# Writing the final norm to four idle tiles, and fetching the next x ahead of the output stores

## The chip, the cores and the metric

The kernel runs on the 8 cores of one Trainium2 chip. Each core takes two of the 16 sequences, and the cores exchange nothing. The metric is the device time of one execution in microseconds, which is that of the slowest core.

## What is computed

One layer of a decoder, float32 in and out, 16 sequences of 2048 tokens and 1024 channels, with 16 meta tokens ahead of each sequence. The reference, cut to its frame:

```python
h = jnp.concatenate([meta, x], axis=1)
u = rms_norm(h, norm_mix_g[l]) @ w_in[l]
c_val, c_gate, q, k, v, g, gate_lr = jnp.split(u, split_idx, axis=-1)
y_conv = conv_group(c_val, c_gate, conv_w[l], conv_b[l], conv_ln_g[l], conv_ln_b[l])
y_gla = gla_group(q, k, v, g, gate_lr, gla_w_gate2[l], gla_gate_b[l], gla_norm_g[l])
h = h + jnp.concatenate([y_conv, y_gla], axis=-1) @ w_out[l]
h = h + swiglu(rms_norm(h, norm_ffn_g[l]), w_ffn_gate[l], w_ffn_up[l], w_ffn_down[l])
y = rms_norm(h, norm_final_g)
return y[:, N_META:]
```

The first half (norm, input projection, convolution, gated linear attention, output projection) is called the mixer here, the SwiGLU half the FFN. The last `rms_norm` is the final norm.

## The kernel before

A core's 4096 tokens are cut into 8 blocks of 512. The residual stream of a block lies in four state tiles `h[s][0..3]` of 128 tokens by 1024 channels in float32, and there are two such sets, `s` = 0 and 1, used by the blocks in turn. While TensorE works on the FFN of block b in set b % 2, it takes in between the mixer of block b+1 in the other set. So at the boundary between two blocks one set is finished: its final norm is made, it is stored, and the x of the block after next in line for that set is fetched into it.

The FFN of a block is 22 steps of gate and up (`gu`): each multiplies the normed state `x2T` with one 128-channel slice of a gate tile and one of an up tile, 8 matmuls each, into `ps0` to `ps3`. Two steps share one pair of weight tiles. The weight tiles are streamed from HBM (`wsc`, bf16) through the eight tiles `wring0` to `wring7`, 512 KB each: two pairs of them in turn for the FFN, the other four for the mixer. A tile is loaded again as soon as TensorE has made its last use of it. SyncE issues these loads in order, and also the 16 copies `rep<-vT` that lay out the input of the convolution. GpSimd issues the output stores and the x fetches, besides a few small operations of its own.

The mixer of a block starts with the norm of its four x tiles (ScalarE squares and sums a tile, L627; VectorE makes the inverse root in six small steps, L595 to L602, and the product `xn_tm`, L639). TensorE transposes each normed tile (L652), and the input projections (`xT` with `wring`) follow, then `wgl` and `wg2` for the decay (L775, L782), whose exponent goes into the tile `spb` (L785).

Nobody writes out the order of the instructions. Every operation is recorded with what it reads and writes, a rank (its place in the plan) and a cost. A planner then plays the program with these costs, a rate and a latency for the transfers, and on each engine takes the ready operation of lowest rank. So an operation whose input is planned to be there earlier moves forward on its engine. The argument `extra` adds to a transfer's planned latency, `rank` sets another place in the plan. At run time each engine goes through its list in that order and waits for semaphores. What one operation must wait for is found from the tiles: a writer waits for all earlier readers and writers of its tile.

The final norm in `final` (L1400) writes each state tile onto itself, the store to `out` (L1403) reads it, and the x fetch into the same tile (L687) can be issued only when this store has landed. All eight transfers stand in GpSimd's list, the four stores first.

Of the kernel before, what the change touches and what calls it, by code (L numbers as in the profile page):

```python
# [7 lines left out]
F32 = mybir.dt.float32  # L8
# [3 lines left out]
ALU = mybir.AluOpType  # L12
# [9 lines left out]
NT = 4  # L22
# [75 lines left out]
class Prog:  # L98
# [7 lines left out]

    def add(self, eng, fn, R=(), W=(), dkey=None, after=(), rank=None, extra=0.0):
        op = Op(eng, fn, dkey is not None, dkey)
        op.extra = extra
        deps = {}  # L110
        for b in R:
            if b.lw is not None:
# [13 lines left out]
        op.deps = list(deps.values())  # L126
        for b in R:
            b.rd.append(op)
# [128 lines left out]
def build_program(nseq, seqlen):  # L257
# [21 lines left out]
    out = nc.dram_tensor("out", [ntok, D], F32, kind="ExternalOutput").ap()  # L279
# [3 lines left out]
    with es:  # L283
# [3 lines left out]
        h = [[sb(f"h{s_}_{t}", [128, D]) for t in range(NT)] for s_ in range(2)]  # L287
# [3 lines left out]
        yT = sb("yT", [128, KC, T], BF16)  # L291
# [3 lines left out]
        spb = sb("spb", [128, 2, T])  # L295
        csb = sb("csb", [128, 2, T])
# [25 lines left out]
        gfin = sb("gfin", [128, D])  # L322
# [40 lines left out]
        def build(wseq):  # L363

            P = Prog()
            Bh = [[Buf(f"h{s_}_{t}") for t in range(NT)] for s_ in range(2)]
            Bxn = [Buf(f"xn{i}") for i in range(3)]
            Bst = [Buf(f"st{i}") for i in range(2 * NT)]
            Bstf = Buf("stf")
# [4 lines left out]
            ByTc = [Buf(f"yTc{c}") for c in range(4)]  # L374
            ByTg = [Buf(f"yTg{t}") for t in range(NT)]
# [6 lines left out]
            Bsp = [Buf(f"sp{hp}") for hp in range(2)]  # L382
            Bcs = Buf("cs")
# [21 lines left out]
            x2f = x2T[:].rearrange("p k n -> p (k n)")  # L405
            stage = [(x2f[:, t * D:(t + 1) * D], Buf(f"stage{t}")) for t in range(NT)]
            Bpre = Buf("pre")
            Bfin = []
            Bwsc = [Buf(f"wsc{i}") for i in range(N_WT)]
            Bps = [Buf(f"ps{i}", psum=True) for i in range(8)]  # L410
# [108 lines left out]
            Bgain = {}  # L519
# [4 lines left out]
            for gt, nm in ((gmix, "gm"), (gffn, "gf"), (gfin, "gl")):  # L524
# [9 lines left out]
                        W=[Bh[0][t]], dkey=f"x0_{t}", extra=(2.0, 3.0, 6.0, 9.0)[t]) for t in range(NT)]  # L534
# [10 lines left out]
            if wseq is not None:  # L545
                for i, sl in enumerate(FIRST[:10]):
# [15 lines left out]
                  R=[Brs], W=[Brs])  # L562
            for s_ in range(4):
                P.add("dve", lambda e, s_=s_: e.tensor_copy(out=id4[s_ * 32:(s_ + 1) * 32, :],
                                                            in_=identf[s_ * 32:(s_ + 1) * 32, s_ * 32:(s_ + 1) * 32]),
                      R=[Bid], W=[Bc2(0)])
# [99 lines left out]
            def mixer(hs, row0, first, meta, load, front=False):  # L666
# [16 lines left out]
                @unit(0.1)  # L683
                def _():
                    if load:
                        for t in range(NT):
                            P.add("sp" if front else "pool", lambda e, t=t: e.dma_start(  # L687
                                out=h[hs][t][:], in_=xin[row0 + t * 128:row0 + (t + 1) * 128, :]),
                                W=[Bh[hs][t]], dkey=f"x1_{t}" if front else f"h{hs}_{t}", after=[P.all[pace[0]]] if front else (),
                                rank=0.0 if front else None, extra=10.0 if front else 0.0)  # L690
                    if first and not meta:
                        P.add("pool", lambda e: e.tensor_copy(out=U[:, 1], in_=S0[:]), R=[BS0], W=[BU[1]])
                        P.add("dve", lambda e: e.memset(clast[:], 1.0), W=[Bcl])
                        P.add("pool", lambda e: e.tensor_copy(out=vT[:, :, 0:32], in_=hist0[:]), R=[Bhist0], W=Bhist)
                    for t in range(NT if front else 1):
                        xni[t] = norm(h[hs][t], Bh[hs][t], gmix, t, stage[t] if front else None, scrap=scrap(t))
# [591 lines left out]
            def ffn(hs, orow0, last):  # L1288
# [102 lines left out]
                def final():  # L1391
                    for t in range(NT):
                        i = nxt("xn", 2)
                        P.add("act", lambda e, t=t, i=i: e.activation(out=xn_tm[i][:], in_=h[hs][t][:], func=AF.Square,
                                                                      accum_out=stf[:, 0, t:t + 1]),
                              R=[Bh[hs][t]], W=[Bxn[i], Bstf])
                    y = rsq_row([stf[:, k, :] for k in range(6)], Bstf, 1.0 / D, RMS_EPS)
                    for t in range(NT):
                        ht, Bht = h[hs][t], Bh[hs][t]
                        P.add("dve", lambda e, t=t, ht=ht: e.scalar_tensor_tensor(out=ht[:], in0=ht[:], scalar=y[:, t:t + 1], in1=gfin[:],  # L1400
                                                                                  op0=ALU.mult, op1=ALU.mult),
                              R=[Bht, Bstf, Bgain[id(gfin)]], W=[Bht])
                        P.add("pool", lambda e, t=t, ht=ht: e.dma_start(out=out[orow0 + t * 128:orow0 + (t + 1) * 128, :], in_=ht[:]),  # L1403
                              R=[Bht], dkey=f"h{hs}_{t}")
                units.append((0.0, final))
                return units

# [17 lines left out]
            for b in range(nb):  # L1425
                f = ffn(b % 2, blocks[b][0], b == nb - 1)
# [7 lines left out]
                mode[0] = md  # L1434
                fn()
            P.rank = 1e9
            P.add("sp", None, W=Bh[0] + Bh[1] + Bwsc + Bfin)
            return P, order

        _, wseq = build(None)  # L1440
        P, _ = build(wseq)
        nc.model_us = P.schedule()
        P.finalize()
# [83 lines left out]
```

How the kernel before makes its waits and increments, by code:

```python
    def emit(self, eng_name, eng, esem, dsem):  # L212
        seen = {}
        for b in self.ops[eng_name]:
            waits = {}
            for a in b.deps:
                if not self._needs_wait(a, b):
                    continue
                if a.dma:
                    s, v = dsem[a.dkey], (self.dcount[a.dkey] if a.dkey.startswith("const") else a.dval)
                else:
                    s, v = esem[a.eng], a.ticket
                k = id(s)
                if k not in waits or waits[k][1] < v:
                    waits[k] = (s, v)
            for k, (s, v) in waits.items():
                if seen.get(k, 0) >= v:
                    continue
                seen[k] = v
                eng.wait_ge(s, v)
            if b.fn is None:
                continue
            ins = b.fn(eng)
            if b.dma:
                ins.then_inc(dsem[b.dkey], 16)
            elif b.sig:
                ins.then_inc(esem[eng_name], 1)
```

## Time and profile before

| what | value |
|---|---|
| median of 3 runs | 1537.0 us (1533.12 to 1546.17) |
| the profiled execution | 1545.81 us, its span 1544.3 us on core 1 |
| spans of the 8 cores | 1513.1 to 1544.3 us |
| TensorE busy on core 1 | 1475.4 us (96% of the span) |
| VectorE, ScalarE, GpSimd busy | 900.2, 565.3, 231.8 us |

The span runs from a core's first to its last instruction. The time of an execution is about 1.5 us more than the span of the slowest core. All cores run the same program on the same amount of data, so a difference between their spans is waiting.

### The profile page before, as it was taken

What the parts mean: (1) busy time and instruction counts of PE and PEld (TensorE: products, weight loads), DVE (VectorE), ACT (ScalarE), POOL (GpSimd) and SP (SyncE); (2) the same over time, 40 slices, a digit from 0 to 9 for tenths busy, and PEclk for the clock granted to TensorE, in tenths of its full rate; (3) what the DMA queues carried; (4) which work ended last, traced back from release to release, by engine and by line L of the source; (5) the groups of instructions that cost most, each with busy time, mean ns of one, the idle gap of its engine ahead of it and who ended that gap; (6) DMA issues with size and microseconds to landing.
All of it is one profiled execution on the core that took longest, in us unless ns stands there. A gap on an engine that the chain in (4) does not pass through costs nothing.

```text
span 1544.3 us, 26362 instructions; the slowest of 8 cores (1513.1 to 1544.3 us)
## 1 busy us (share of the span) xinstructions
PE 1475.4 (96%) x8258; PEld 688.7 (45%) x8258; DVE 900.2 (58%) x1821; ACT 565.3 (37%) x880; POOL 231.8 (15%) x327
## 2 busy tenths in 40 slices
PE   4978999989999999999999989999999999999998
PEld 2433444434444444444444444444444444444443
DVE  6654455257655685555855567654766567655532
ACT  4465422134523344233442335322352234523113
POOL 2241421110420104000030002201031010300000
PEclk9989999999999999999999999999999999999999
DMA  9999589988676853357633765447554474444652
GB/s 184 258 214 223 153 170 199 199 270 215 173 193 190 246 180 124 123 191 218 180 110 123 227 196 160 131 152 241 160 160 137 151 245 145 147 149 150 207 158 99
DMA packets 79943, 276.08 MB, mean 179 GB/s; under 512 B 10928, under 2 KB 11312, under 8 KB 79808
## 3 DMA queue, kind: packets, MB, share of 16 engines
q1 hardware_dynamic: 55440, 188.79, 39.6%
q0 software_dynamic: 23184, 83.96, 22.9%
q10 hardware_dynamic: 1184, 1.65, 0.4%
q8 instruction: 70, 1.15, 0.3%
q14 instruction: 65, 0.53, 0.1%
HBM read 249.45 MB, written 41.94 MB: 189 GB/s over the span
## 4 chain that ended last, share of the span: by engine, by line
PE 82%; DMA 9%; issue 3%; SPq 2%; DVE 2%; ACT 2%; DVEq 0%; POOL 0%; ACTq 0%; POOLq 0%
PE ps L661 55%; PE ps L1326 17%; DMA wring<-wsc 4%; PE ps L923 3%; DMA h<-xin 2%; SPq L826 2%; PE ps L652 2%; PE ps L1358 1%; DMA h<-wpack 1%; DMA out<-h 1%; PE ps L782 1%; PE ps L1228 0%; DMA rep<-vT 0%; PE ps L948 0%; PE ps L951 0%
## 5 line engine op out<-in xcount | busy, mean ns | idle before, releaser
L661 PE MATMUL ps<-x2T,wring 128*128 128x512 bf16 x2752 | 619.4, 381 | 9.6 <-DMA wring<-wsc 8.6
L661 PEld LDWEIGHTS ps<-x2T,wring 128*128 128x128 bf16 x2752 | 265.4, 98 | 336.9 <-issue 33.2
L1326 PE MATMUL ps<-wring,actT 128*128 128x512 bf16 x1320 | 297.1, 379 | 3.1 <-DVE actT L1307 2.0
L1304 ACT ACTIVATE ftmp<-ps 128x512 f32<-128x512 f32 x176 | 104.2, 595 | 289.7 <-PE ps L661 260.9
L1305 DVE SCALAR_TENSOR_TENSOR ftmp<-ftmp,ps 128x512 f32<-128x512 f32 x176 | 119.9, 684 | 153.6 <-ACT ftmp L1304 152.0
L1326 PEld LDWEIGHTS ps<-wring,actT 128*128 128x128 bf16 x1320 | 127.7, 98 | 151.4 <-issue 4.0
L661 PE MATMUL ps<-xT,wring 128*128 128x512 bf16 x736 | 165.6, 382 | 1.9 <-ACT xT L655 1.3
L1307 DVE SCALAR_TENSOR_TENSOR actT<-ftmp,ps 128x512 bf16<-128x512 f32 x176 | 119.9, 684 | 43.3 <-PE ps L661 39.3
L759 DVE SCALAR_TENSOR_TENSOR rep<-vT,wtap,rep 128x512 f32<-128x512 bf16 x180 | 134.4, 747 | 9.7 <-DVE acf L882 0.4
L661 PE MATMUL ps<-wring,yT 128*128 128x512 bf16 x512 | 116.5, 379 | 0.0
L661 PEld LDWEIGHTS ps<-xT,wring 128*128 128x128 bf16 x736 | 72.0, 98 | 89.9 <-issue 6.5
L661 PE MATMUL ps<-wring,xT 128*128 128x512 bf16 x448 | 107.2, 386 | 3.8 <-DMA wring<-wsc 3.8
L627 ACT ACTIVATE xn_tm<-h 128x1024 bf16<-128x1024 f32 x60 | 63.2, 1054 | 75.3 <-DMA h<-xin 40.3
L1271 DVE TENSOR_TENSOR h<-h,ps 128x512 f32<-128x512 f32 x64 | 43.8, 685 | 62.9 <-PE ps L661 62.0
L1335 DVE TENSOR_TENSOR h<-h,ps 128x512 f32<-128x512 f32 x60 | 38.4, 680 | 67.8 <-PE ps L1326 67.8
L655 ACT ACTIVATE x2T<-ps 128x1024 bf16<-128x1024 bf16 x32 | 32.6, 1023 | 121.8 <-PE ps L652 121.8
L1403 POOL DMA_DIRECT2D out<-h x28 | 15.3, 545 | 404.7 <-DVE h L1400 399.4
L661 PEld LDWEIGHTS ps<-wring,yT 128*128 128x128 bf16 x512 | 49.3, 98 | 58.2 <-issue 0.8
L661 PEld LDWEIGHTS ps<-wring,xT 128*128 128x128 bf16 x448 | 43.6, 99 | 57.9 <-issue 10.9
L652 PE MATMUL ps<-ident,xn_tm 128*128 128x128 bf16 x488 | 38.5, 225 | 31.6 <-DVE xn_tm L639 18.5
L1139 POOL TENSOR_TENSOR Rbd<-U,acf 64x256 bf16<-64x256 f32 x64 | 45.1, 704 | 131.2 <-PE ps L661 51.3
L923 PE MATMUL ps<-rep,wcv 128*32 128x512 bf16 x832 | 51.2, 396 | 4.7 <-DMA rep<-vT 4.7
(211 smaller groups left out, 1351.5 us busy)
## 6 DMA issues: line engine op xcount, KB each, us to landing
wring<-wsc SPq DMA_DIRECT2D x320, 512.0 KB, 4.5
wring<-wpack POOLq DMA_DIRECT2D x50, 512.0 KB, 8.5
wsc<-wring POOLq DMA_DIRECT2D x38, 512.0 KB, 7.8
out<-h POOLq DMA_DIRECT2D x28, 512.0 KB, 7.1
h<-xin POOLq DMA_DIRECT2D x24, 512.0 KB, 11.6
rep<-vT SPq DMA_DIRECT2D x96, 102.0 KB, 2.2
h<-xin SPq DMA_DIRECT2D x8, 512.0 KB, 12.0
actT<-wpack POOLq DMA_DIRECT2D x6, 512.0 KB, 24.2
```

Of the source, the lines that this page charges most:

```text
L627: P.add("act", lambda e: e.activation(out=xn, in_=ht[:], func=AF.Square, accum_out=stt[:, 0:1]), R=[Bht], W=[Bx, Bs_])
L652: ins = e.transpose(out=ptb[:, kc, :], in_=xn[:, kc * 128:(kc + 1) * 128], identity=ident[:])
L661: ins = e.matmul(pt_ap, lhsT=lhs(kc), rhs=rhs(kc), start=(kc == 0), stop=(kc == KC - 1))
L759: P.add("dve", lambda e: e.scalar_tensor_tensor(out=y, in0=src, scalar=wtap[:, c, k:k + 1], in1=y, op0=ALU.mult, op1=ALU.add), R=[BvT[c], ...
L923: ins = e.matmul(pcv[g * 32:(g + 1) * 32, :], lhsT=wcv[:, c, g, a, :], rhs=rep[:, g, c, 4 * a:4 * a + T], start=(a == 0), stop=(a == 7))
L1139: P.add("pool", lambda e, t=t, hh=hh, rows=rows, c_=c_: e.tensor_tensor(out=Rbd[rows, t, :, hh, :], in0=U[rows, c_, :, :], in1=acf[rows, : ...
L1271: P.add("dve", lambda e, hh_=hh_, pt=pt: e.tensor_tensor(out=hh_, in0=hh_, in1=pt[:], op=ALU.add), R=[Bpt, Bh[hs][t]], W=[Bh[hs][t]])
L1304: P.add("act", lambda e: e.activation(out=th[:], in_=pg[:], func=AF.Tanh, scale=0.5), R=[Bpg], W=[Bth])
L1305: P.add("dve", lambda e: e.scalar_tensor_tensor(out=th[:], in0=th[:], scalar=1.0, in1=pg[:], op0=ALU.add, op1=ALU.mult), R=[Bpg, Bth], W=[ ...
L1307: P.add("dve", lambda e: e.scalar_tensor_tensor(out=actT[:, j, :], in0=th[:], scalar=0.5, in1=pu[:], op0=ALU.mult, op1=ALU.mult), R=[Bpu, ...
L1326: ins = e.matmul(ps[t][:], lhsT=actT[:, j, t * 128:(t + 1) * 128], rhs=wd3[:, j - 4 * s_, :], start=(j == 0), stop=(j == NJ - 1))
L1335: P.add("dve", lambda e, t=t, hh_=hh_: e.tensor_tensor(out=hh_, in0=hh_, in1=ps[t][:], op=ALU.add), R=[Bps[t], Bh[hs][t]], W=[Bh[hs][t]])
```

## The change

The final norm of a block (all but the last, whose tail is another function) no longer writes onto the state tiles but into four other places of 128 by 1024 float32: `spb`, `csb`, and the two halves of `yT`. The stores read these. The state tiles are then free for the next x as soon as the norm has read them. The four stores get a rank 40 places later and wait for the last of the four norms, which puts them behind the x fetches in GpSimd's list. The planner is told that these fetches take 4 us longer.

```diff
+            flat = [yT[:, 4 * i:4 * i + 4, :].rearrange("p a n -> p (a n)").bitcast(F32) for i in range(2)]
+            ohome = [(spb[:].rearrange("p a n -> p (a n)"), Bsp), (csb[:].rearrange("p a n -> p (a n)"), [Bcs]),
+                     (flat[0], ByTc), (flat[1], ByTg)]
...
-                                rank=0.0 if front else None, extra=10.0 if front else 0.0)
+                                rank=0.0 if front else None, extra=10.0 if front else 4.0)
...
-                        P.add("dve", lambda e, t=t, ht=ht: e.scalar_tensor_tensor(out=ht[:], in0=ht[:], scalar=y[:, t:t + 1], in1=gfin[:],
-                                                                                  op0=ALU.mult, op1=ALU.mult),
-                              R=[Bht, Bstf, Bgain[id(gfin)]], W=[Bht])
-                        P.add("pool", lambda e, t=t, ht=ht: e.dma_start(out=out[orow0 + t * 128:orow0 + (t + 1) * 128, :], in_=ht[:]),
-                              R=[Bht], dkey=f"h{hs}_{t}")
+                        P.add("dve", lambda e, t=t, ht=ht: e.scalar_tensor_tensor(out=ohome[t][0], in0=ht[:], scalar=y[:, t:t + 1],
+                                                                                  in1=gfin[:], op0=ALU.mult, op1=ALU.mult),
+                              R=[Bht, Bstf, Bgain[id(gfin)]], W=ohome[t][1])
+                    normed = P.all[-1]
+                    for t in range(NT):
+                        P.add("pool", lambda e, t=t: e.dma_start(out=out[orow0 + t * 128:orow0 + (t + 1) * 128, :], in_=ohome[t][0]),
+                              R=ohome[t][1], dkey=f"out{t}", after=[normed], rank=P.rank + 40)
...
-            P.add("sp", None, W=Bh[0] + Bh[1] + Bwsc + Bfin)
+            P.add("sp", None, W=Bh[0] + Bh[1] + Bwsc + Bfin + Bsp + [Bcs] + ByTc + ByTg)
```

GpSimd's list at the second boundary (between blocks 1 and 2 of the FFN, around 505 us of the trace), before:

```order
L1403 DMA out<-h1_0 128x1024
L1403 DMA out<-h1_1 128x1024
L1403 DMA out<-h1_2 128x1024
L1403 DMA out<-h1_3 128x1024
L687 DMA h1_0<-xin 128x1024
L687 DMA h1_1<-xin 128x1024
L687 DMA h1_2<-xin 128x1024
L687 DMA h1_3<-xin 128x1024
L835 COPY vT<-vT 128x3x32
```

and of the changed kernel, with the fetches first (`out<-yT` stands twice, as x2):

```order
L690 DMA h1_0<-xin 128x1024
L690 DMA h1_1<-xin 128x1024
L690 DMA h1_2<-xin 128x1024
L690 DMA h1_3<-xin 128x1024
L1408 DMA out<-spb 128x1024
L1408 DMA out<-csb 128x1024
L1408 DMA out<-yT 128x1024 x2
L838 COPY vT<-vT 128x3x32
```

Eight transfers stand there as before, in the other order. The planner moves more than these. TensorE's list at the same boundary, before, from the fourth pair of gate and up weights (`wring2`, `wring3`) to the third transpose (L652):

```order
L661 MATMUL ps0<-x2T,wring2 128x512 x8
L661 MATMUL ps1<-x2T,wring3 128x512 x8
L661 MATMUL ps2<-x2T,wring2 128x512 x8
L661 MATMUL ps3<-x2T,wring3 128x512 x8
L661 MATMUL ps0<-x2T,wring0 128x512 x8
L652 MATMUL ps4<-ident,xn_tm1 128x128 x8
L661 MATMUL ps1<-x2T,wring1 128x512 x8
L661 MATMUL ps2<-x2T,wring0 128x512 x8
L652 MATMUL ps5<-ident,xn_tm0 128x128 x8
L661 MATMUL ps3<-x2T,wring1 128x512 x8
L661 MATMUL ps0<-x2T,wring2 128x512 x8
L652 MATMUL ps6<-ident,xn_tm1 128x128 x8
```

and of the changed kernel, the same stretch:

```order
L664 MATMUL ps0<-x2T,wring2 128x512 x8
L664 MATMUL ps1<-x2T,wring3 128x512 x8
L664 MATMUL ps2<-x2T,wring2 128x512 x8
L655 MATMUL ps4<-ident,xn_tm1 128x128 x8
L664 MATMUL ps3<-x2T,wring3 128x512 x8
L664 MATMUL ps0<-x2T,wring0 128x512 x8
L655 MATMUL ps5<-ident,xn_tm0 128x128 x8
L664 MATMUL ps1<-x2T,wring1 128x512 x8
L664 MATMUL ps2<-x2T,wring0 128x512 x8
L655 MATMUL ps6<-ident,xn_tm1 128x128 x8
L664 MATMUL ps3<-x2T,wring1 128x512 x8
L664 MATMUL ps0<-x2T,wring2 128x512 x8
```

Each transpose stands two groups of 8 matmuls earlier; 15 such groups of the FFN stand ahead of the first one, where there were 17. Two groups return behind the `wgl` matmuls, after the first projections.

SyncE's list ahead of and behind the 16 `rep` copies of that boundary, before (L826), from the load of the eighth pair of gate and up weights (`wring0`, `wring1`) on:

```order
L469 DMA wring0<-wsc 128x2048
L469 DMA wring1<-wsc 128x2048
L469 DMA wring6<-wsc 128x2048
L469 DMA wring7<-wsc 128x2048
L469 DMA wring4<-wsc 128x2048
L469 DMA wring5<-wsc 128x2048
L826 DMA rep<-vT 32x1632 x16
L469 DMA wring2<-wsc 128x2048
L469 DMA wring3<-wsc 128x2048
```

and of the changed kernel:

```order
L472 DMA wring6<-wsc 128x2048
L472 DMA wring7<-wsc 128x2048
L472 DMA wring4<-wsc 128x2048
L472 DMA wring5<-wsc 128x2048
L829 DMA rep<-vT 32x1632 x16
L472 DMA wring0<-wsc 128x2048
L472 DMA wring1<-wsc 128x2048
L472 DMA wring2<-wsc 128x2048
L472 DMA wring3<-wsc 128x2048
```

The load of that pair now stands behind the 16 copies.

## Rows read from the trace of the kernel before

**Rows 1.** Cores: span and mean granted TensorE clock.
```profile
core 1: 1544.3 us, clock 0.990
core 3: 1513.2 us, clock 0.995
core 6: 1538.6 us, clock 0.993
```

**Rows 2.** TensorE's waits on core 1: total us, times, longest us.
```profile
PE ps L652 <- DVE stn L600: 13.1, 6, 3.1
PE ps L661 <- DMA wring<-wsc: 12.4, 10, 3.8
```

**Rows 3.** TensorE's waits on core 6, same columns.
```profile
PE ps L661 <- DMA wring<-wsc: 15.0, 15, 3.1
...
PE ps L652 <- DVE stn L600: 7.9, 6, 2.1
```

**Rows 4.** Timeline of TensorE, core 1, 484 to 535 us: start, duration, work.
```profile
496.19 22.72 PE L661 MATMUL ps<-x2T,wring 128*128 128x512 bf16 x104
519.58 5.34 PE L661 MATMUL ps<-x2T,wring 128*128 128x512 bf16 x24 [0.67 <-DMA wring<-wsc]
525.47 1.89 PE L661 MATMUL ps<-x2T,wring 128*128 128x512 bf16 x8 [0.55 <-DMA wring<-wsc]
529.10 0.61 PE L652 MATMUL ps<-ident,xn_tm 128*128 128x128 bf16 x8 [1.75 <-DVE stn L600]
529.55 3.62 PE L661 MATMUL ps<-x2T,wring 128*128 128x512 bf16 x16
```

**Rows 5.** Timeline of GpSimd, core 1, the same stretch.
```profile
506.46 0.53 POOL L1403 DMA_DIRECT2D out<-h  x1 [29.03 <-DVE h L1400]
507.65 0.53 POOL L1403 DMA_DIRECT2D out<-h  x1 [0.67 <-DVE h L1400]
...
511.84 0.53 POOL L687 DMA_DIRECT2D h<-xin  x1 [1.27 <-DMA out<-h]
513.34 0.53 POOL L687 DMA_DIRECT2D h<-xin  x1 [0.97 <-DMA out<-h]
```

**Rows 6.** Timeline of ScalarE, the same stretch: the square of the second x tile.
```profile
525.97 1.06 ACT L627 ACTIVATE xn_tm<-h 128x1024 bf16<-128x1024 f32 x1 [3.20 <-DMA h<-xin]
```

**Rows 7.** Timeline of VectorE, the same stretch.
```profile
504.50 4.87 DVE L1400 SCALAR_TENSOR_TENSOR h<-h,stf,gfin 128x1024 f32<-128x1024 f32 x4
...
527.23 0.15 DVE L595 TENSOR_SCALAR stn<-stn 128x1 f32<-128x1 f32 x1 [3.01 <-ACT xn_tm L627]
```

**Rows 8.** Landing of the four x fetches (L687) issued from 506 to 522 us.
```profile
DMA to landing us min/median/max: 9.7/10.9/12.5
```

**Rows 9.** DMA of core 1, 505 to 535 us: queues (packets, MB, share), issues by line.
```profile
q0 software_dynamic: 1152, 4.19, 45.9%
q1 hardware_dynamic: 1051, 3.85, 41.7%
...
out<-h POOLq DMA_DIRECT2D x4, 512.0 KB, 6.9
```

**Rows 10.** Timeline of TensorE, core 1, 1078 to 1091 us (fifth boundary).
```profile
1084.90 5.30 PE L661 MATMUL ps<-x2T,wring 128*128 128x512 bf16 x16
```

**Rows 11.** Windows of core 1: busy us by engine, granted clock, DMA share, GB/s.
```profile
1084.90:1090.00 5.10, 5.10 (x19) 2.00 (x17) 4.30 (x13) 2.06 (x3) 0.00 (x0) 0.67 0.32 104
```

**Rows 12.** Landing of the two weight loads (L469) issued at 515.5 and 517.3 us.
```profile
DMA to landing us min/median/max: 9.6/10.3/11.1
```

**Rows 13.** Timeline of SyncE's queue, core 1, 556 to 575 us.
```profile
559.90 9.79 SPq L826 DMA_DIRECT2D rep<-vT  x16
569.85 4.16 SPq L469 DMA_DIRECT2D wring<-wsc  x4
```

**Rows 14.** Timeline of TensorE, core 1, 538 to 600 us: the eighth pair's first groups.
```profile
572.97 3.62 PE L661 MATMUL ps<-x2T,wring 128*128 128x512 bf16 x16
```

**Rows 15.** Timeline of ScalarE, core 1: first write to `spb` behind the boundary.
```profile
560.28 0.69 ACT L785 ACTIVATE spb<-ps,gb 128x512 f32<-128x512 f32 x1 [0.21 <-PE ps L782]
```

**Rows 16.** DMA issues of the whole span: count, KB each, median us to landing.
```profile
wring<-wsc SPq DMA_DIRECT2D x320, 512.0 KB, 4.5
...
actT<-wpack POOLq DMA_DIRECT2D x6, 512.0 KB, 24.2
```

## The prediction

> **What bounds the kernel now.** I read the cores first. All do the same work, yet core 3 ends at 1513.2 us and core 1, which sets the time, at 1544.3 us [rows 1]. The difference of 31 us is waiting, and TensorE's list of waits says for what. Six times, once at each boundary that has an x to fetch, core 1's first transpose waits for the norm of the new x: 13.1 us together. Ten times it waits for a streamed weight tile: 12.4 us [rows 2], of which I find 5.1 us at these six boundaries and the rest elsewhere. Core 6 divides its loss the other way, 7.9 us for x and 15.0 us for weights [rows 3].
>
> The timeline of one boundary shows the mechanism. The FFN begins at 496.19 us. Its 104 matmuls (13 groups of 8, 1.73 us a group) run through, then come two gaps of 0.67 and 0.55 us for weights and one of 1.75 us for x, and the first transpose starts at 529.10 us [rows 4]. The final norm runs from 504.50 us [rows 7]. The stores are issued from 506.46 us, the first two x fetches only at 511.84 and 513.34 us, when the first two stores have landed [rows 5], and x needs 9.7 to 12.5 us to land [rows 8]. The second x tile is there at about 525.9 us, and its square starts at 525.97 us [rows 6]. This is the one that counts: VectorE's list has the second tile's first small step (L595) ahead of the last step and the product of the first tile, so the first transpose waits for the second x. VectorE stood 3.01 us before that step [rows 7]. From the square to the transpose are 3.1 us.
>
> A third part of the loss hangs on the second. After the wait at the fifth boundary the next 16 matmuls took 5.30 us [rows 10], where others take 3.62 [rows 4], and the granted clock in that stretch was 0.67 [rows 11], so a part of it ran at the lower of the two levels. That is 1.7 us. I find it at three boundaries (713, 1085 and 1270 us): 5.0 us.
>
> **The change part by part.** The final norm itself costs what it did: four products of the same shape, 4.87 us together [rows 7], into other tiles. Its new waits are for earlier readers of `spb`, `csb` and `yT`; the last matmuls that read `yT` are over before 496 us, when the FFN begins, so they cost nothing. The next writer of `spb` is the exponent at 560.28 us [rows 15]. The store from `spb` is issued at about 512 us; even a landing of 24.2 us, the longest median in the trace [rows 16], leaves 24 us. That wait is hidden.
>
> *x comes earlier.* The fetch of the second x tile now waits for the second norm alone, as the second store did: 507.65 us instead of 513.34, 5.7 us earlier [rows 5]. Its landing I bound by the stores' 6.9 us, which now go behind it and had the queue's head before [rows 9], and by its own longest, 12.5 us [rows 8]: 514.6 to 520.2 us. I take 516, nearer to the stores, since nothing but the first x stands ahead of it. But TensorE also comes earlier to the transpose, since two groups (3.45 us) now stand behind it: at 523.0 us, which is 519.58 plus two groups [rows 4]. It needs x by 523.0 - 3.1 = 519.9 us. At 516 there are 4 us to spare, at the upper bound 0.3 us are missing. So the wait for x goes, with the lower clock behind it: 13.1 + 5.0 = 18.1 us of core 1.
>
> *Weights become the next that is late.* The two loads of the fifth pair, issued at 515.5 and 517.3 us, took 9.6 and 11.1 us [rows 12]: there at 525.1 and 528.4 us. In the new list TensorE reaches the second of these tiles after group 14 (523.0 us), a transpose of 0.45 us, two groups and a transpose: 527.4 us. It waits 1.0 us there, in place of the 0.55 us that it waited for the first tile: 0.5 us more. At the boundaries at 689 and 1059 us, whose weight gaps are now smaller or missing because x held TensorE up, the same sum gives 1.1 to 1.4 us. I take 0.8 us for each of the six, 4.8 us.
>
> *The eighth pair stands behind the copies.* The 16 copies hold SyncE's queue for 9.79 us [rows 13]. The projections that feed them come two groups earlier, so they end at about 566.4 us instead of 569.85 us, and with 4.5 us to land [rows 16] the first tile of the pair is there at 570.9 us. TensorE needs it at 572.97 us [rows 14]. So 2 us of cover are left and the price is nothing; it begins when the copies start over 2 us later against TensorE.
>
> *GpSimd's list* loses its four waits for stores. What follows the eight transfers there waits for the `rep` copies some 50 us later, so nothing comes earlier by it. SyncE's and ScalarE's lists carry the same operations.
>
> *A rule against it.* In the 30 us of the boundary the pool queue moved 4.19 MB and the weight queue 3.85 MB, with 45.9% and 41.7% of the DMA engines' time [rows 9]. The Trainium skill says in "DMA: Bandwidth & Descriptors", section "Queues, rings and completion order", that each DMA engine takes turns between the queues that have work, packet by packet. By that rule the order inside the pool queue gives the weights nothing: they get half as long as any of the eight transfers is open, which is the second rival; by the sum above they lose only 0.8 us.
>
> **The sum.** 18.1 - 4.8 = 13.3 us on core 1. Core 6 would come to about the same place by losing its 7.9 us for x: 1538.6 - 7.9 = 1530.7, against 1544.3 - 13.3 = 1531.0. Against the profiled execution's own 1545.8 us that is 1532.5. This execution lies 8.8 us over the median of 1537.0. If the median run lost that much less at its boundaries, where core 1 lost 13.1 + 5.1 + 5.0 = 23.2 us, then its gain shrinks in proportion to 13.3 x 14.4 / 23.2 = 8.3 us; if it lost less elsewhere, the gain stays 13.3. I take the middle, 11 us: 1526 us.
>
> **The rivals.** *First, the weights ease too.* x is off the queue by 520 us, and the stores that follow need nobody's wait. If weights land sooner beside stores than beside x, the boundary becomes that of core 3, which loses next to nothing there. The cap is all of the 23.2 us, 14.4 in the median run: 1537 - 20 = 1517. For it: core 3 shows that such a boundary exists. Against it: the pool queue carries the same 4.19 MB.
>
> *Second, weights take the place of x.* If the transfers of a boundary are the bound, TensorE that no longer waits for x waits for the weights behind it. For it: the two queues fill 87.6% of the DMA time [rows 9], and core 6 lost twice as much to weights as to x [rows 3]. Then only the clock's 5.0 us or less come back, and it is 1535 us. Against it: when the x of core 1 kept TensorE waiting longest, 3.1 us, no weight gap stood in that boundary.
>
> *Third, and on the other side, the burst slows the weights.* The changed kernel issues eight transfers in about 10 us, where four waited for landings before. If a deeper queue takes more than half, the loads of the fourth and fifth pairs land later. Up to 13.3 / 6 = 2.2 us later costs only the gain. From 4.8 us on (13.3 and 1% of the time, 15.4 us, over six boundaries) the kernel is over 1% slower; at 5 us it is 1537 + 30 - 13.3 = 1554 us. For it: loads in the crowded opening took 24.2 us [rows 16], 10.3 here [rows 12]. Against it: two to four pool transfers were open all through this stretch and the shares were still near half each [rows 9].
>
> *Fourth, x is late as before*, because it shares the DMA engines with the weights; with the transpose two groups earlier the upper bound above costs 0.3 us, so this too would be a gain, and I count it with the forecast.
>
> **How the numbers follow.** Forecast 0.54 (1526), first rival 0.20 (1517), second 0.18 (1535), third 0.08 (1554). A run of this kernel tells about 1% from no change: below 1521.6 us is faster, above 1552.4 slower. Of the forecast a quarter lies below 1521.6, since its gain may be 8 to 16 us and the runs before spread over 13 us: faster 0.20 + 0.14 = 0.34, slower 0.07, the same 0.59. The range takes in the first and the second rival with 3 us on either side and leaves the third out: 1514 to 1538.
>
> **What would show it.** Right, if the first transposes of core 1 and its like follow the matmuls without a wait for `stn`, x fetches are issued within 6 us of the norm's start, the clock behind the transposes is 1.0, and gaps for `wring` remain, 1 to 2 us at each boundary. Wrong, if the gaps for weights grow past 2.5 us (second and third rival), if a gap stands at the eighth pair behind the `rep` copies, or if the spread between cores 1 and 3 stays 31 us. The prediction is also wrong if the 31 us come from the opening: core 1's first final norm may already be late, and that the change doesn't touch.

## The result and the profile after

The changed kernel takes 0.9947 of the time of the kernel before, with a 95% interval of 0.9931 to 0.9963 (1533.5 us against 1540.8 us in the median of 19 and 14 runs on one chip; of 21 runs each, the slow ones, over 1.5% above the quickest of their kernel, are left out). That is a gain of half a per cent, 8 us of 1537. The forecast, 1526.0 of 1537.0, was a ratio of 0.9928, 11 us. The profiled execution went from 1545.8 to 1534.3 us: 11.5 us, where 13.3 were forecast.

First the cores after, span and clock, against [rows 1]:

```profile
core 0: 1526.9 us, clock 0.991
core 1: 1512.3 us, clock 0.995
core 2: 1515.7 us, clock 0.994
core 3: 1532.8 us, clock 0.991
core 4: 1509.6 us, clock 0.996
core 5: 1524.8 us, clock 0.994
core 6: 1528.6 us, clock 0.992
core 7: 1511.7 us, clock 0.995
```

Core 3 now sets the time, and the spread is 23 us in place of 31. TensorE's waits on core 3 from 330 to 1260 us, a stretch that holds the gaps of all six boundaries (us in total, times, longest):

```profile
PE ps L664 <- DMA wring<-wsc: 10.4, 6, 2.4
PE ps L664 <- DVE stn L598: 0.9, 1, 0.9
PE ps L664 <- ACT xn_tm L630: 0.2, 1, 0.2
```

No first transpose waits for `stn` any more: the 13.1 us of [rows 2] are gone. The wait for weights has doubled. In the kernel before, core 1 shows for 330 to 1290 us, which holds its six boundaries:

```profile
PE ps L661 <- DMA wring<-wsc: 5.1, 7, 1.4
PE ps L661 <- DVE stn L595: 0.8, 1, 0.8
```

Where the weights are late, the timeline of TensorE on core 3 shows, at the boundary that answers to [rows 4] (the FFN begins at 497.45 us, the final norm at 505.77):

```profile
497.45 21.00 PE L664 MATMUL ps<-x2T,wring 128*128 128x512 bf16 x96
519.38 1.89 PE L664 MATMUL ps<-x2T,wring 128*128 128x512 bf16 x8 [0.93 <-DVE stn L598]
523.38 3.61 PE L664 MATMUL ps<-x2T,wring 128*128 128x512 bf16 x16 [2.12 <-DMA wring<-wsc]
526.83 0.61 PE L655 MATMUL ps<-ident,xn_tm 128*128 128x128 bf16 x8
527.28 3.62 PE L664 MATMUL ps<-x2T,wring 128*128 128x512 bf16 x16
```

The gaps stand ahead of groups 13 and 14 (counted from 0), where the two tiles of the fourth pair are first used. The transpose follows its matmuls at once, and no gap comes behind it. The fourth pair is issued at 509.8 and 511.5 us; its landing, in us from issue, was

```profile
DMA to landing us min/median/max: 9.2/10.4/11.6
```

The second tile is there at 511.5 + 11.6 = 523.1 us, and the matmul starts at 523.38. The first is there at 519.0; the trace puts the gap of 0.93 us ahead of it down to a step of VectorE that ends at the same moment. TensorE comes to this tile 13 groups (22.5 us) into the FFN, and the tile is issued 14.1 us into it: what it takes beyond 8.4 us is waited for. On core 1 before, the same pair landed in 6.1 and 9.1 us, and that was the gap of 0.67 us in [rows 4]. In the mean of the six boundaries the second tile took 9.0 us on core 1 before and takes 10.4 on core 3 now. The fifth pair, the one of [rows 12], landed a little sooner than before (9.4 and 10.2 us). GpSimd's timeline on core 3 shows what is open beside the fourth pair:

```profile
507.80 0.53 POOL L690 DMA_DIRECT2D h<-xin  x1 [31.20 <-DVE spb L1403]
508.99 0.53 POOL L690 DMA_DIRECT2D h<-xin  x1 [0.66 <-issue]
510.17 0.53 POOL L690 DMA_DIRECT2D h<-xin  x1 [0.65 <-issue]
511.37 0.53 POOL L690 DMA_DIRECT2D h<-xin  x1 [0.67 <-DVE ftmp L1308]
512.03 0.54 POOL L1408 DMA_DIRECT2D out<-spb  x1
512.56 0.54 POOL L1408 DMA_DIRECT2D out<-csb  x1
513.09 1.05 POOL L1408 DMA_DIRECT2D out<-yT  x2
```

The second x goes out 3.2 us after the norm's start at 505.77 us, where it was 8.8 us in [rows 5] (513.34 against 504.50 us), the fourth after 5.6 us, and the stores right behind it. The x fetches need 5.9 to 12.2 us to land (9.7 to 12.5 in [rows 8]), the stores 14.3 to 18.8.

The lower clock has changed its place. It is gone behind the transposes, but two of the six boundaries show it behind a gap for weights: after 2.39 and 2.42 us of waiting the next 16 matmuls take 5.30 us (at 337 us) and 5.20 us (at 706 us), where the others take 3.62. The window of 704 to 711 us on core 3 (columns as in [rows 11]):

```profile
704.00:711.00 7.00, 4.58 (x15) 1.75 (x15) 3.43 (x11) 0.60 (x1) 0.00 (x0) 0.76 1.00 401
```

The granted clock there is 0.76, so part of the stretch ran at 1.2 GHz. Behind the 0.93 and 2.12 us of the second boundary it did not fall (1.00 from 521 to 534 us).

### The profile page after: what moved, and what is told of

Its sections match the earlier page's. It is cut to its first block, busy times and chain, and to the rows that moved or that the text cites. A ratio compares the mean times of both kernels' runs of the same rounds, so it can differ in the third digit from the quotient of the medians.

```text
span 1532.8 us, 26389 instructions; the slowest of 8 cores (1509.6 to 1532.8 us)
## 1 busy us (share of the span) xinstructions
PE 1472.5 (96%) x8258; PEld 688.2 (45%) x8258; DVE 897.3 (59%) x1821; ACT 563.9 (37%) x880; POOL 232.0 (15%) x327
## 4 chain that ended last, share of the span: by engine, by line
PE 87%; DMA 7%; SPq 2%; issue 1%; ACT 1%; DVE 1%; DVEq 0%; POOL 0%; ACTq 0%; POOLq 0%
PE ps L664 59%; PE ps L1329 18%; DMA wring<-wsc 5%; PE ps L926 3%; SPq L829 2%; PE ps L655 2%; DMA h<-wpack 1%; PE ps L1361 1%; PE ps L785 1%; DMA rep<-vT 1%; PE ps L1231 0%; PE ps L951 0%; PE ps L954 0%; PE ps L1196 0%; PE ps L1191 0%
## 5 line engine op out<-in xcount | busy, mean ns | idle before, releaser
L664 PE MATMUL ps<-x2T,wring 128*128 128x512 bf16 x2752 | 618.9, 380 | 13.3 <-DMA wring<-wsc 12.1
L1310 DVE SCALAR_TENSOR_TENSOR actT<-ftmp,ps 128x512 bf16<-128x512 f32 x176 | 119.9, 685 | 44.1 <-PE ps L664 41.4
L690 POOL DMA_DIRECT2D h<-xin x24 | 13.0, 542 | 334.0 <-DVE spb L1403 322.6
```

What stands on the lines that cost most here:

```text
L664: ins = e.matmul(pt_ap, lhsT=lhs(kc), rhs=rhs(kc), start=(kc == 0), stop=(kc == KC - 1))
L1310: P.add("dve", lambda e: e.scalar_tensor_tensor(out=actT[:, j, :], in0=th[:], scalar=0.5, in1=pu[:], op0=ALU.mult, op1=ALU.mult), R=[Bpu, ...
```

## The experiments

The theory after the result (A): x is in time, and what is left is the fourth pair, slowed by the stores that are now open beside it. The rivals: x alone slows it (B), the bytes of a boundary cost the same wherever they stand (C), or the planner's new place for the transposes matters (D). All ratios are to the kernel before, as the 0.9947 of the changed kernel is.

**The stores left out.**

```diff
-                    for t in range(NT):
-                        P.add("pool", lambda e, t=t: e.dma_start(out=out[orow0 + t * 128:orow0 + (t + 1) * 128, :], in_=ohome[t][0]),
-                              R=ohome[t][1], dkey=f"out{t}", after=[normed], rank=P.rank + 40)
```

> The 28 stores of the first seven blocks are left out, so their part of the output is not written; all else, and the order on the other engines, is that of the changed kernel. Theory A (the eight transfers of the pool queue that are open together slow the loads of the fourth pair of weight tiles, and TensorE's gaps for wring there are what is left of the loss): with four transfers the gaps of 1 to 2.4 us at the fourth pair shrink below 0.5 us on the slow core, some 9 us in all, ratio to the kernel before 0.989 (the changed kernel stands at 0.9947). Rival B (the x reads alone slow these loads; the stores are issued behind them and land later than the fourth pair anyway): the gaps stay, ratio 0.9945, within 0.002.

Measured: 0.9877 (0.9825 to 0.9930). On the slowest core three waits of 0.2 us each are all that is left between 330 and 1260 us. Rival B falls: x alone leaves the weights in time.

**The stores moved behind the fourth transpose.**

```diff
+            held = []
...
                         transp(xni[t], xT[:, :, t * 128:(t + 1) * 128], BxT[t])
...
+                        if t == NT - 1 and held:
+                            held.pop()([P.all[-2]])
...
-                    for t in range(NT):
-                        P.add("pool", lambda e, t=t: e.dma_start(out=out[orow0 + t * 128:orow0 + (t + 1) * 128, :], in_=ohome[t][0]),
-                              R=ohome[t][1], dkey=f"out{t}", after=[normed], rank=P.rank + 40)
+                    def stores(after):
+                        for t in range(NT):
+                            P.add("pool", lambda e, t=t: e.dma_start(out=out[orow0 + t * 128:orow0 + (t + 1) * 128, :], in_=ohome[t][0]),
+                                  R=ohome[t][1], dkey=f"out{t}", after=after)
+                    if orow0 + 2 * T < ntok:
+                        held.append(stores)
+                    else:
+                        stores([normed])
```

> The four stores of a block are issued behind the fourth transpose of the next mixer, about 20 us later than in the changed kernel; the order on TensorE, VectorE, ScalarE and SyncE is the same. Theory A: the fourth pair lands beside four x reads alone, its gaps fall as in the kernel without stores; the stores then share with the sixth and seventh pairs, which have more slack, ratio 0.989 to 0.991. Rival B (x reads alone): gaps at the fourth pair as in the changed kernel, ratio 0.9947. Rival C (the total moved in a boundary counts, wherever the stores stand): the gaps move to the sixth and seventh pairs, ratio 0.994 to 0.997.

Measured: 0.9876 (0.9833 to 0.9919), 1520.2 us in the median. It beats both kernels: by 1.2% the one before, by 0.7% (0.9876 / 0.9947) the changed one. TensorE on its slowest core, 7, runs through the boundary:

```profile
496.13 26.18 PE L665 MATMUL ps<-x2T,wring 128*128 128x512 bf16 x120
522.14 0.61 PE L656 MATMUL ps<-ident,xn_tm 128*128 128x128 bf16 x8
```

and its whole list of waits from 330 to 1260 us is one row:

```profile
PE ps L665 <- DVE stn L606: 0.2, 1, 0.2
```

The stores are issued from 535.24 us. Landing of the fourth pair, of the fifth, and of these stores, in this order:

```profile
DMA to landing us min/median/max: 6.9/7.5/8.0
...
DMA to landing us min/median/max: 4.3/4.3/4.4
...
DMA to landing us min/median/max: 3.5/4.7/5.8
```

So the stores took 14 to 19 us beside x and weights and 3.5 to 5.8 us a little later, and they took the weights' time with them. Rival C falls: the same bytes cost nothing 25 us later. The cores of this kernel still span 1503.1 to 1520.6 us, and that spread is there at the first boundary, where their FFNs begin at 297.6 to 315.0 us: it comes from the opening, which no edit here touches.

**Two of the four stores moved.** As above, with stores 0 and 1 issued at once and 2 and 3 held.

```diff
-                    def stores(after):
-                        for t in range(NT):
+                    def stores(after, ts=(2, 3), rank=None):
+                        for t in ts:
...
+                        stores([normed], (0, 1), P.rank + 40)
                         held.append(stores)
...
```

> Two of the four stores are issued as in the changed kernel, two behind the fourth transpose of the next mixer; all other orders as in the changed kernel. If the price goes with the bytes that are open beside the fourth pair: half of the gain of holding all stores, gaps at the fourth pair of 0.3 to 1.2 us on the slow core, ratio 0.990 to 0.9925. If it goes with the depth of the queue above some number of transfers: nearly all of the gain, ratio 0.987 to 0.989. If a single store is enough to slow the pair: ratio 0.993 to 0.995.

Measured: 0.9916 (0.9884 to 0.9948), a little under half of the way from the changed kernel to the one with all four held (0.9947 - 0.9916 of 0.9947 - 0.9876). The fourth pair landed in 8.6 and 9.8 us at the second boundary of its slowest core, where all four early stores gave up to 11.6 and none 8.0. The middle value is the one forecast for a price that goes with the bytes; the interval reaches into both of the other forecasts, so this run alone doesn't settle it. The landing points the same way: the second tile of the fourth pair takes 8.1 us with no early store, 8.7 with two and 9.3 with four, in the mean of all cores and the six boundaries.

**The stores held until the first transpose only.** All four, as in the first of these two diffs, with one line changed:

```diff
-                        if t == NT - 1 and held:
+                        if t == 0 and held:
```

> The stores are held until the first transpose of the next mixer, some 19 us after the start of the final norm: later than in the changed kernel (6 to 8 us), earlier than in the kernel whose stores stand behind the fourth transpose (31 us). The fourth pair of weight tiles has landed by then, the fifth has not. If only the overlap with the fourth pair costs something (theory A in its narrow form): no gaps, ratio 0.987 to 0.989. If the stores cost wherever a pair with little slack is on its way (theory A in its wide form): gaps of 1 to 2 us move to the fifth and sixth pairs, ratio 0.991 to 0.995.

Measured: 0.9894 (0.9840 to 0.9947). TensorE's waits on core 0, the slowest, from 330 to 1260 us:

```profile
PE ps L665 <- DVE stn L599: 1.9, 2, 1.0
PE ps L665 <- DMA wring<-wsc: 1.4, 1, 1.4
PE ps L665 <- DVE stn L604: 0.5, 1, 0.5
```

That is 3.8 us where the changed kernel has 11.5. (A row of 15 stops of up to 0.2 us, 2.4 us together, for which the trace names no cause, `issue`, is left out; some cores of the kernel before show one like it.) All 3.8 us stand at the fourth pair, ahead of this core's stores, and none at the fifth or sixth, where the wide form of A had put them. At the first boundary this pair took 9.4 and 11.1 us although none of the core's own stores was issued yet, which A doesn't explain. The middle value lies between the two forms of A and the interval holds both; what is clear is that a delay of 13 us brings most of what 25 us bring.

**The stores ahead of x.** The idle tiles stay; x waits for the last norm and for no landing.

```diff
+            lastn = []
...
-                                W=[Bh[hs][t]], dkey=f"x1_{t}" if front else f"h{hs}_{t}", after=[P.all[pace[0]]] if front else (),
+                                W=[Bh[hs][t]], dkey=f"x1_{t}" if front else f"h{hs}_{t}", after=[P.all[pace[0]]] if front else lastn,
...
-                    normed = P.all[-1]
+                    lastn[:] = [P.all[-1]]
...
-                              R=ohome[t][1], dkey=f"out{t}", after=[normed], rank=P.rank + 40)
+                              R=ohome[t][1], dkey=f"out{t}")
```

> The four idle tiles are kept, the stores stand ahead of the x fetches, and x waits for the last norm alone and for no landing. The planner then puts the first transpose four groups later on TensorE. If theory A holds whichever kind of transfer stands first, the loads of the fourth pair take as long as in the changed kernel and the gaps there stay near 1 to 2.4 us; x lands 3 to 5 us later than in the changed kernel, but the first transpose too stands later, so no wait for stn: ratio 0.993 to 0.996. If reads slow reads more than writes do (rival B), the fourth pair lands 1 to 2 us sooner and the gaps move to the fifth pair: ratio 0.990 to 0.995. If the order of x ahead of the stores is what brought the gain, the wait for stn is back: ratio 0.998 to 1.003.

Measured: 1.0009 (0.9973 to 1.0044): the gain is gone. The second x tile is there 16 to 23 us after the norm's start (7 to 13 in the changed kernel, all cores and boundaries). On core 3, the slowest, the fourth pair is quicker than on core 3 of the changed kernel (second tile 9.1 us against 10.4, mean of six boundaries) and the fifth slower (9.9 and 12.2 us against 8.1 and 9.2). TensorE's waits there from 330 to 1280 us:

```profile
PE ps L665 <- DMA wring<-wsc: 10.2, 13, 2.6
PE ps L665 <- DVE stn L606: 7.4, 3, 2.7
PE ps L665 <- DVE stn L604: 2.1, 1, 2.1
```

**The same with TensorE's order of the changed kernel**: the planner's figure `extra` at -4.0 in place of 4.0.

> As in the kernel with the stores ahead of the x fetches, but with the planner's figure at -4, so that TensorE's order is that of the changed kernel to the row. What differs from the changed kernel is the order in the pool queue (stores ahead of x) and the place of the small steps of the norm of x on VectorE and ScalarE. If x ahead of the stores is what brought the gain: x lands some 4 us later, the first transposes wait 2 to 4 us for stn in each boundary, ratio 1.000 to 1.008. If the earlier kernel with the stores first lost only because the planner put its transposes later: the ratio is that of the changed kernel, 0.993 to 0.996.

Measured: 1.0124 (1.0072 to 1.0177), worse than forecast. x lands 9.6 to 13.9 us after its issue at 518.51 us, as expected, but the price is more than a late transpose. The planner believed x to be early and put its small steps ahead of evictions. Core 6, VectorE:

```profile
529.50 0.15 DVE L599 TENSOR_SCALAR stn<-stn 128x1 f32<-128x1 f32 x1 [7.16 <-ACT xn_tm L631]
...
530.20 0.69 DVE L1309 SCALAR_TENSOR_TENSOR ftmp<-ftmp,ps 128x512 f32<-128x512 f32 x1
```

The profiled execution, 1546.6 us, was the quickest of its series (1558.5 us in the median), so its rows show less than the whole loss. VectorE stands 7.16 us at the head of its list for x, the evictions of `ps` wait behind it, and so TensorE waits in the middle of its matmuls, not at the transpose:

```profile
PE ps L665 <- DVE stn L606: 13.1, 6, 3.6
PE ps L656 <- DVE stn L604: 5.2, 6, 1.1
```

So the idle tiles alone bring nothing: in both kernels with the stores ahead x is late and the gain is gone. The order inside the pool queue, x ahead of the stores, is what brings the gain of the change. How much each of the two loses hangs on where the planner put the steps that wait for x.

**The planner's figure.** `extra` at 8.0, and in a second kernel at 0.0.

```diff
-                                rank=0.0 if front else None, extra=10.0 if front else 4.0)
+                                rank=0.0 if front else None, extra=10.0 if front else 8.0)
```

> The DMAs are those of the changed kernel; only the planner's figure for the delay of x is 8 in place of 4, which puts two more groups of matmuls ahead of the first transpose on TensorE (136 matmuls in place of 120). Theory A: x has slack there and the gaps stand at the fourth pair, which lies ahead of the transposes in either order: ratio 0.994 to 0.996, gaps at the fourth pair unchanged. Rival D (the transpose as placed in the changed kernel still costs something, or stands where it hides a weight load): a gap moves to the fifth or sixth pair or vanishes, ratio different by over 0.002 from 0.9947.

> The changed kernel with the planner's figure for x back at 0: the first transposes stand behind 104 matmuls in place of 120, all DMAs in the order of the changed kernel. TensorE comes there some 14 us after the start of the norm, the second x can be normed at 15 to 16 us. If x is the one that is late then: a wait for stn of 1 to 2 us returns, and it covers the gap for the fourth pair, which TensorE needs at the same place: ratio 0.993 to 0.997. If the planner's figure brought a good part of the gain: 0.998 or more. If the fourth pair alone sets the end, nothing changes: 0.994 to 0.996, with wring gaps as in the changed kernel.

Measured: 0.9957 (0.9925 to 0.9989) and 0.9936 (0.9909 to 0.9963). Both intervals hold the changed kernel's 0.9947, so the place of the transposes, 104, 120 or 136 matmuls into the FFN, decides nothing that can be measured; rival D falls. With 0.0 the wait for x that I expected doesn't come back as a row of its own on core 6, the slowest (330 to 1260 us):

```profile
PE ps L664 <- DMA wring<-wsc: 3.7, 3, 2.1
PE ps L664 <- issue: 2.4, 15, 0.2
PE ps L664 <- ACT xn_tm L630: 2.2, 2, 1.8
```

The 1.8 us of the last row, too, end when the first tile of a fourth pair has just landed (1246.3 us; the matmul starts at 1246.65).

**Stores late and the planner's figure at 0.0 together.**

> Both edits that helped or did no harm together: stores behind the fourth transpose, planner's figure for x at 0, so that the first transposes stand behind 104 matmuls. With the stores out of the stretch neither x nor the fourth pair is late, and the planner's figure has nothing left to win: ratio 0.986 to 0.989, as with the stores moved alone. If x is too late for the earlier place: a wait for stn or xn_tm of about 1 us in each boundary, ratio 0.990 to 0.993.

Measured: 0.9867 (0.9847 to 0.9887), the same as with the stores moved alone. One wait of 0.2 us is left on its slowest core between 330 and 1260 us.

**The stores in a third queue.**

```diff
-                        P.add("pool", lambda e, t=t: e.dma_start(out=out[orow0 + t * 128:orow0 + (t + 1) * 128, :], in_=ohome[t][0]),
+                        P.add("act", lambda e, t=t: e.dma_start(out=out[orow0 + t * 128:orow0 + (t + 1) * 128, :], in_=ohome[t][0]),
```

> The stores go out from ScalarE's queue in place of GpSimd's, at the same time (about 6 us after the start of the final norm); x fetches and TensorE's order as in the changed kernel. If the queues share the DMA engines in turns, three queues are open beside the fourth pair in place of two: its loads come later by 2 to 4 us more, gaps of 3 to 5 us on the slow core, ratio 0.999 to 1.008. If it is the bytes that are open in the stretch that count, whichever queue they stand in: gaps as in the changed kernel, ratio 0.993 to 0.997. ScalarE's own time for the four issues can add up to 2 us at a boundary where the transposes' evictions wait for it.

Measured: 0.9980 (0.9964 to 0.9997), between the two forecasts: dearer than the changed kernel, cheaper than was estimated from turns of three queues. On core 5, the slowest, the fourth pair lands in 8.7 and 11.1 us, no later than on core 3 of the changed kernel, while the stores land in 9.5 to 17.3 us instead of 14.3 to 18.8. What is new is that the quick cores lose as well. Core 0 (1514.5 us) from 320 to 1245 us:

```profile
PE ps L664 <- DMA wring<-wsc: 6.5, 4, 1.8
PE ps L664 <- DVE stn L598: 0.9, 1, 0.9
```

and core 1 of the changed kernel in the same stretch:

```profile
PE ps L664 <- DMA wring<-wsc: 1.0, 1, 1.0
```

In the mean of the six boundaries the second tile of the fourth pair takes 9.7 to 10.9 us on the eight cores; the changed kernel has four at 8.6 to 8.7. Every gap on core 5 ends as a tile of the fourth pair lands, so ScalarE's own time for the four issues doesn't show. So the bytes alone don't set the price: stores in a queue of their own land sooner and take more from the weights than the same stores behind x. The queues of core 0 between 501.4 and 504.9 us, 18 to 21.5 us into its FFN (packets, MB, share of the DMA engines' time; q1 is the weights', q0 GpSimd's, q10 ScalarE's):

```profile
q10 hardware_dynamic: 125, 0.49, 34.2%
q0 software_dynamic: 138, 0.48, 34.1%
q1 hardware_dynamic: 127, 0.48, 33.9%
```

These thirds agree with the rule in the Trainium skill, "DMA: Bandwidth & Descriptors", section "Queues, rings and completion order", that each DMA engine takes turns between the queues with work. The third queue costs 0.3% of the time here (0.9980 against 0.9947).

## Why the prediction was right and wrong

**The norm into other tiles costs nothing.** Right: the four products stand at 505.77 to 510.6 us back to back, and no wait for `spb`, `csb` or `yT` shows.

**x comes in time, and the clock behind it returns.** Right as a step. The second fetch goes out 5.6 us earlier against the norm (8.8 to 3.2), 5.7 were forecast, and its x was to land 11.5 us after the norm's start (516 us against 504.50). The square of the second tile on core 3 now waits for nothing, 11.6 to 12.6 us after the norm's start with that of the first:

```profile
517.37 1.05 ACT L630 ACTIVATE xn_tm<-h 128x1024 bf16<-128x1024 f32 x1
...
518.41 1.05 ACT L630 ACTIVATE xn_tm<-h 128x1024 bf16<-128x1024 f32 x1
```

The 13.1 us are gone, and so is the lower clock behind them. What the step didn't see is that the clock can fall behind the next wait as well: 3.3 us of it (5.30 + 5.20 - 2 x 3.62) stand behind gaps for weights now.

**Weights become the next that is late, 4.8 us.** This is the step that failed, in its place and its size. I carried the landing times of before over to the changed kernel and looked for the tile that TensorE would then reach too early. That gave the second tile of the fifth pair. The landing times changed: the second tile of the fourth pair went from 9.1 to 11.6 us at the second boundary and from 9.0 to 10.4 in the mean of six, at the point where TensorE had had 0.67 us of gap already. At the boundaries core 1 before lost 5.1 + 0.8 us in gaps among the matmuls; core 3 after loses 10.4 + 0.9 + 0.2 us and the 3.3 us of clock, 14.8 in all. The term measured 8.9 us, not 4.8. Of these 8.9 us, 5.6 are gaps, only 0.8 more than the sum had, though at another pair: that this size came near is chance. The other 3.3 are the lower clock behind the gaps, which the sum put at nothing without a reason.

With 8.9 the sum is 18.1 - 8.9 = 9.2 us at the boundaries. From the FFN of the first boundary to that of the last core 1 before took 1110.2 us (312.85 to 1423.04), core 3 after 1099.7 (312.30 to 1412.04): 10.5 us less, of which 1.3 are not accounted for. The remaining 1.0 us of the 11.5 lie ahead of this stretch and behind it.

**The eighth pair behind the copies costs nothing.** Right: 

```profile
557.64 9.80 SPq L829 DMA_DIRECT2D rep<-vT  x16
567.59 15.99 SPq L472 DMA_DIRECT2D wring<-wsc  x8
```

and TensorE shows no gap from 562 to 584 us.

**The rule on turns between queues.** I set this rule, which the prediction quotes from the Trainium skill, "DMA: Bandwidth & Descriptors", section "Queues, rings and completion order", aside by the sum. Its shares are there: 18 to 21.5 us into the FFN the pool queue and the weight queue had 50.4% and 44.1% of the DMA engines' time on core 3 of the changed kernel and 54.3% and 45.5% on core 7 of the one with the stores moved away, and three queues had a third each. But the weights did not lose by their share: on core 3 all transfers together were slower, as the last section shows.

**The rivals.** Against the first rival I had written that the pool queue carries the same 4.19 MB; the bytes are the same, but they stand at another moment, and moving them on by 25 us brought more than that rival's reason hoped for in a boundary: no gap at all. Its 20 us are not worked out; the cap beside them was 23.2 us, or 14.4 in the median run. An argument against the second rival was misread: the boundary that was to have no weight gap has one of 0.78 us at 1079.47 us, which the trace lists under a step of VectorE and which ends when the first tile of the fifth pair has just landed (1069.9 + 9.2 = 1079.1 us). The third rival had the effect, a burst behind which the fourth pair lands later, by 2.5 us at the second boundary (9.1 to 11.6) instead of the 4.8 from which it would have decided the sign; only the fourth pair was slowed. Its reason, a deeper queue that takes more than half, is not what the shares show.

**The median.** Two figures stood for the gain of the median run, 8.3 and 13.3 us, and I took the middle, 11. The measured ratio gives 8, so the lower one was near; since the sum behind it was 4 us too high, that is no proof of the scaling. The three runs that the forecast started from, 1537.0 us in the median, lie low in their longer series, which has 1540.8. Of the 7.5 us between the forecast of 1526 and the 1533.5 us measured, 3.8 are this start and 3.7 the smaller gain (7.3 us from 1540.8 instead of 11).

**What would have made it wrong.** Gaps for weights over 2.5 us were named; the longest is 2.42, but at the second boundary two add up to 3.05, so that sign was there at one place. And the spread does come in part from the opening: with no gaps left at any boundary, 1503.1 to 1520.6 us remain.

## What to carry to other kernels

When transfers are moved earlier, work out anew when the weights beside them land, and what the clock does behind a gap: the landing times of the trace before are not those of the kernel after. Put the reads that someone waits for at the head of the queue, and hold stores that nobody waits for until the crowded stretch is over; here that was worth more (0.7%) than the change itself (0.5%). Find that stretch from landing times: 4.3 us for a tile in quiet, 9 to 12 us in the crowd.

## What the runs showed of the hardware that was not expected

After the change cores 0 and 1, 2 and 3, 4 and 5, 6 and 7 each split into one at 1510 to 1516 us and one at 1525 to 1533. The one that reached its first final norm later is the slow one (319.2 against 313.3 us, 320.7 against 316.6, 320.5 against 309.5, 323.1 against 313.6), so 4 to 11 us of the split are there before the first boundary. The rest comes at the boundaries.

At the second one the fourth pair of core 3, the later of its two, lands in 9.2 and 11.6 us, and that of core 1, the earlier of its two, in 6.6 and 8.7 us with the same transfers open. In the mean of six boundaries the second tile takes 9.6 to 10.4 us on the four later cores and 8.6 to 8.7 on the four earlier ones (9.8 to 10.4 and 8.2 to 8.8 in the kernels with the planner's figure at 8.0 and 0.0); with the stores moved behind the fourth transpose it takes 7.8 to 8.3 us on all eight.

It is not the share of the weight queue that differs, but what all transfers of a core move together. From 18 to 21.5 us into the FFN at the second boundary, core 3 of the changed kernel (515.4 to 518.9 us) and core 7 with the stores moved (514.1 to 517.6 us), columns as in [rows 9]:

```profile
q0 software_dynamic: 105, 0.41, 50.4%
q1 hardware_dynamic: 116, 0.41, 44.1%
...
q0 software_dynamic: 204, 0.73, 54.3%
q1 hardware_dynamic: 166, 0.60, 45.5%
```

The engines are busy in both, and move 0.82 MB in the one and 1.33 MB in the other. The Trainium skill says in "HBM Reference", section "Specifications (TRN2)", that the two cores of a domain share its bandwidth; the split into such pairs fits that. So does the kernel before: where the two cores of a pair began the FFN of the first boundary within 5 us of each other (0 and 1, 6 and 7, each counted from its own first instruction), both lost 15.7 to 20.4 us at the six boundaries to x and weights; where they began 9 to 10 us apart, 2.3 to 7.4 us. But no run here lets one core of a pair go without the other, so the cause stays open. That holds for theory A too: the stores were moved on all cores at once, and whether it is a core's own stores or its neighbour's that slow the fourth pair was not tried. It also means that a price read from the slowest core is not that of every core.

With the stores ahead of x the fourth pair landed in 6.4 and 7.7 us (core 6, second boundary), as fast as beside x alone, though eight transfers of the pool queue were open there as well; in the mean of all cores and boundaries the second tile took 7.8 us there. Whether that is stores against reads or the partner core at another moment was not tried apart.
